# High and low parts of the activations side by side: one 512-wide matmul for two 256-wide ones

## What was changed

High and low part of an activation lie in one buffer, low first, so that for each of the 8 contraction chunks one matmul of 512 columns passes both under one stationary weight tile. Low weights still pass 256 columns, onto the high half. A tile now fills one PSUM bank with two halves that have to be added: a slab takes two banks, and the four banks hold two slabs instead of four. The sum is made on VectorE with a `tensor_reduce` (queries, FFN1) or, in the second half of U, by a copy of one half on ScalarE into `u_part` and an addition on VectorE, ahead of the Gelu. In FFN1 ScalarE no longer takes the ReLU but the copy to `hid_hi`. In both FFN products `split_lo` of odd tiles moves from GpSimd to VectorE. The first half of U keeps its 256-wide passes, and V's are untouched.

```diff
+            mlp_parts = scope.enter_context(nc.sbuf_tensor("mlp_parts", [P, DC, 2, SEQ], F32R))
+        mlp_lo, mlp_hi = mlp_parts[:, :, 0, :], mlp_parts[:, :, 1, :]
...
+        u_part = sb("u_part", [P, 2, SEQ])
...
+            h_parts = scope.enter_context(nc.sbuf_tensor("h_parts", [P, DC, 2, SEQ], F32R))
+        hT_lo, hT_hi = h_parts[:, :, 0, :], h_parts[:, :, 1, :]
...
+        def tile_by_parts_tensor(t, bank, e, parts, lo_tiles, ready=None):
+            def w(split, c):
+                return split[:, e, c * P:(c + 1) * P]
+            if ready is None:
+                for c in range(DC):
+                    nc.tensor.matmul(ps[:, bank, :], w(split_hi, c), parts[:, c, :, :].rearrange("p a n -> p (a n)"),
+                                     start=(c == 0), stop=False, skip_group_check=True)
...
+            t.eng.wait_ge(lo_made[e], lo_tiles)
+            for c in range(DC):
+                ins = nc.tensor.matmul(ps[:, bank, SEQ:2 * SEQ], w(split_lo, c), parts[:, c, 1, :],
+                                       start=False, stop=(c == DC - 1), skip_group_check=True)
+                if c == 0:
+                    ins.then_inc(hi_free, 1)
+            ins.then_inc(lo_free, 1)
+
+        def parts_sum_vector(dst, bank):
+            src = ps[:, bank:bank + 2, :].rearrange("p a (q n) -> p a n q", q=2)
+            return nc.vector.tensor_reduce(dst.rearrange("p (a n) -> p a n", a=2), src, AX, ALU.add)
...
# U, second half: TensorE
+                    t.eng.wait_ge(u_added, i * 8 + (l * 32 + j - 31))
+                    for e in range(2):
+                        tile = first_tile + 2 * j + e
+                        t.eng.wait_ge(hi_made, i * 16 + (tile + 1))
+                        tile_by_parts_tensor(t, (2 * j + e) % 4, e, h_parts, i * 8 + (tile // 2 + 1))
# ScalarE
+            def late_copy(i, j):
+                nc.scalar.activation(u_part[:, :, :], ps[:, bank:bank + 2, 0:SEQ], ACT.Copy).then_inc(u_copied, 1)
+            def late_gelu(i, j):
+                a.eng.wait_ge(u_added, i * 8 + (l * 32 + j - 29))
+                nc.scalar.activation(at(gate, i, 16 * SEQ, 2 * j * SEQ, 2 * SEQ),
+                                     u_part[:, :, :].rearrange("p a n -> p (a n)"), ACT.Gelu).then_inc(u_drained, 1)
# VectorE
+        def u_sum_vector(v, l, i, j):
+            v.eng.wait_ge(u_copied, i * 8 + (l * 32 + j + 1))
+            nc.vector.tensor_tensor(u, u, ps[:, bank:bank + 2, SEQ:2 * SEQ], ALU.add).then_inc(u_added, 1)
...
# FFN1: VectorE, a slab
+            def square(i, j):
+                v.eng.wait_ge(lo_free, i * 8 + (TILE0[f"ffn1_{l}"] + 2 * j + 4))
+                parts_sum_vector(h, 2 * (j % 2)).then_inc(mlp_drained, 1)
+                nc.vector.scalar_tensor_tensor(out=h, in0=h, scalar=0.0, in1=h, op0=ALU.max, op1=ALU.mult) \
+                    .then_inc(mlp_squared, 1)
+            def low(i, j):
+                v.eng.wait_ge(hid_hi_made, i * 4 + (l * 16 + j + 1))
+                nc.vector.tensor_tensor(lo, hid[:, j, :], hi.bitcast(F32), ALU.subtract).then_inc(hid_made, 1)
+            def hidden(i, j, first=False):
+                ffn_lo_vector(v, f"ffn1_{l}", i, j)
+                if j or not first:
+                    square(i if j else i - 1, (j - 1) % 4)
+                if j >= 2 or not first:
+                    low(i if j >= 2 else i - 1, (j - 2) % 4)
-                    nc.vector.tensor_tensor(h, h, h, ALU.mult).then_inc(mlp_squared, 1)
-                    nc.vector.tensor_copy(hi, h).then_inc(mlp_squared, 1)
-                    nc.vector.tensor_tensor(lo, h, hi.bitcast(F32), ALU.subtract).then_inc(hid_made, 1)
# split_lo of odd FFN tiles, on VectorE
+        def ffn_lo_vector(v, name, i, j):
+            tile = TILE0[name] + 2 * j + 1
+            v.eng.wait_ge(hi_made, i * 8 + (tile + 1))
+            v.eng.wait_ge(lo_free, i * 8 + (tile + 1))
+            nc.vector.tensor_tensor(split_lo[:, 1, :], ring[:, (START[name] + j) % RING, D:2 * D],
+                                    split_hi[:, 1, :].bitcast(F32), ALU.subtract).then_inc(lo_made[1], 1)
```

More of the change, by code:

```diff
@@ L220, in build @@
         slab_used = sem("slab_used")
-        hi_made, lo_made = sem("hi_made"), sem("lo_made")
+        hi_made = sem("hi_made")
+        lo_made = [sem("lo_made_even"), sem("lo_made_odd")]
         gate_lo_made = sem("gate_lo_made")
@@ L510, in norm_scalar, with norm_vector @@
                 .then_inc(scalar_steps, a.step(f"{name}.xn1"))
[L512 removed]
+        def norm_vector(v, name, gain, sc, sh, dst=hT):
             norm_first_vector(v, name)
[L514 removed]
+            norm_rest_vector(v, name, gain, sc, sh, dst)
         def norm_first_vector(v, name):
@@ L978, in build @@
         assert B.at <= 4224
-        def split_gemm_T(t, name, weights, blocks, hi, lo, nbanks=4):
+        def tile_by_parts_tensor(t, bank, e, parts, lo_tiles, ready=None):
[5 more added lines that the diff above has]
+                                     start=(c == 0), stop=False, skip_group_check=True)
+            else:
+                for n in (1, 0):
+                    for c in range(DC):
+                        ready(n, c)
+                        nc.tensor.matmul(ps[:, bank, n * SEQ:(n + 1) * SEQ], w(split_hi, c), parts[:, c, n, :],
+                                         start=(n == 1 and c == 0), stop=False, skip_group_check=True)
+            t.eng.wait_ge(lo_made[e], lo_tiles)
+            for c in range(DC):
+                ins = nc.tensor.matmul(ps[:, bank, SEQ:2 * SEQ], w(split_lo, c), parts[:, c, 1, :],
[3 more added lines that the diff above has]
+            ins.then_inc(lo_free, 1)
@@ L983, in split_gemm_T @@
+        def parts_sum_vector(dst, bank):
+            src = ps[:, bank:bank + 2, :].rearrange("p a (q n) -> p a n q", q=2)
+            return nc.vector.tensor_reduce(dst.rearrange("p (a n) -> p a n", a=2), src, AX, ALU.add)
+        def split_gemm_T(t, name, weights, blocks, parts):
             for b in range(blocks):
                 tile = TILE0[weights] + b
[L985 to L989, removed]
@@ L990, in split_gemm_T @@
-                t.eng.wait_ge(hi_made, tile + 1)
[L991 to L1001, removed]
@@ L1002, in split_gemm_T, with ready @@
-                ins.then_inc(lo_free, 1)
+                bk = b % 4
+                for mark in free[bk]:
+                    t.wait_ge(*when(mark))
+                t.eng.wait_ge(hi_made, tile + 1)
+                def ready(n, c):
+                    t.wait_ge(*when(f"{name}.{('lo', 'hi')[n]}{c}"))
+                tile_by_parts_tensor(t, bk, b % 2, parts, tile // 2 + 1, None if b else ready)
+                free[bk] = [f"{name}.out{b // 2}"]
                 if b % 2:
                     new_marks[f"{name}.full{b // 2}"] = ("L", 2 + tile + 1)
-                    free[bk] = [f"{name}.out{b // 2}"]
@@ L1036, in u_slab @@
                                              start=(part is hT_hi and c == 0), stop=False)
-                    t.eng.wait_ge(lo_made, i * 16 + (tile + 1))
+                    t.eng.wait_ge(lo_made[e], i * 8 + (tile // 2 + 1))
                     for c in range(DC):
@@ L1077, in split_hi_scalar, with split_lo_gpsimd @@
             nc.scalar.activation(split_hi[:, e, :], ring[:, slot, e * D:(e + 1) * D], ACT.Copy).then_inc(hi_made, 1)
-        def split_lo_gpsimd(g, name, i0, i1):
-            g.eng.wait_ge(lo_made, i0 * 8 + TILE0[name])
-            with g.eng.Fori(i0, i1) as i:
+        def split_lo_gpsimd(g, name, steps):
+            for e in range(2):
+                if TILE0[name]:
+                    g.eng.wait_ge(lo_made[e], TILE0[name] // 2)
+            with g.eng.Fori(0, steps) as i:
                 for j in range(4):
                     slot = (START[name] + j) % RING
-                    for e in range(2):
+                    for e in range(1 if name[0] == "f" else 2):
                         tile = TILE0[name] + 2 * j + e
@@ L1131, in drain, with late_step @@
                     .then_inc(u_drained, 1)
+            def late_copy(i, j):
+                a.eng.wait_ge(lo_free, i * 16 + (TILE0[f"u{l}"] + 2 * j + 4))
+                a.eng.wait_ge(u_drained, i * 8 + (l * 68 + j + 4))
+                bank = 2 * (j % 2)
+                nc.scalar.activation(u_part[:, :, :], ps[:, bank:bank + 2, 0:SEQ], ACT.Copy).then_inc(u_copied, 1)
[3 more added lines that the diff above has]
+                                     u_part[:, :, :].rearrange("p a n -> p (a n)"), ACT.Gelu).then_inc(u_drained, 1)
+            def late_step(i, first):
+                for j in range(8):
+                    for e in range(2):
+                        split_hi_scalar(a, f"u{l}", i, j, e, 8)
+                    if j == 0 and first:
+                        drain(i - 1, 7)
+                        continue
+                    if j >= 2 or not first:
+                        late_gelu(i if j >= 2 else i - 1, (j - 2) % 8)
+                    late_copy(i if j else i - 1, (j - 1) % 8)
```

(96 more changed lines are left out.)

29 lines of the change are left out of this document (13 added, 16 removed).

## What the kernel has to compute

```python
q = (xb @ w_q).reshape(PEER_BLOCK, PEER_HEADS, PEER_QDIM)       # 1024 -> 2048
...                                                             # top 16 of 16384 experts, per head
a = jax.nn.gelu(jnp.einsum('pd,phkd->phk', xb, u_tab[e]), approximate=False)
return jnp.einsum('phk,phkd->pd', g * a, v_tab[e])

def sq_relu_mlp(h, w1, w2):                                     # 1024 -> 4096 -> 1024
    return jnp.square(jax.nn.relu(h @ w1)) @ w2
```

## Baseline

| stage | tiles (both layers) | what the profile shows |
|---|---|---|
| PEER queries | 32 | 24 matmuls of 256 columns a tile |
| U, first half | 128 | the same; `split_lo` on GpSimd, mean 2608 ns over all stages |
| U, second half | 128 | 500 to 550 us: TensorE 50.00 of 50 us busy, VectorE 37.49, ScalarE 20.31, GpSimd 0.00 |
| V | 256 | 12 matmuls of 512 columns a tile; `split_lo` on VectorE, mean 1219 ns |
| FFN1 | 64 | 2350 to 2410 us: TensorE 59.58 of 60 us busy (515 matmuls), VectorE 53.76, ScalarE 28.05, GpSimd 60.00 |
| FFN2 | 64 | 2430 to 2490 us: TensorE 60.00 of 60 us busy (258 matmuls), VectorE 10.61, GpSimd 54.05 |

### Profiler output for the unedited kernel

One profiled execution on the slowest core, in us unless ns is written; L12 is line 12 of the kernel. 1 busy time (PEld: TensorE's weight loads), 2 busy tenths in 40 slices (PEclk: granted clock), 3 DMA queues, 4 the chain that ended last, 5 costly groups with the idle time before them and its releaser, 6 DMA issues.

```text
span 2890.1 us, 49945 instructions
## 1 busy us (share of the span) xinstructions
PE 2667.8 (92%) x17938; PEld 2259.6 (78%) x17938; DVE 1932.1 (67%) x3188; ACT 1046.9 (36%) x1501; POOL 862.4 (30%) x521
## 2 busy tenths in 40 slices
PE   5988999999999997899999999999978799878898
PEld 4458999998877874689999998778864588655886
DVE  6522996777898674519977778987744587234880
ACT  1214444333434441144444434344411143311443
POOL 2005994000000000058960000000111079610686
PEclk9989999999999998889999999999989899999899
DMA  8524555444567785144554544678857345462454
GB/s 344 205 73 146 180 183 176 161 160 162 171 228 253 258 280 190 59 160 161 180 178 162 160 164 166 221 239 276 275 214 255 108 145 183 167 232 95 136 180 142
DMA packets 147039, 536.77 MB, mean 186 GB/s; under 512 B 16720, under 2 KB 17104, under 8 KB 146144
## 3 DMA queue, kind: packets, MB, share of 16 engines
q1 hardware_dynamic: 115088, 417.08, 43.2%
q0 software_dynamic: 30528, 113.26, 11.2%
q10 hardware_dynamic: 1296, 4.72, 0.4%
HBM read 531.85 MB, written 3.15 MB: 185 GB/s over the span
## 4 chain that ended last, share of the span: by engine, by line
PE 75%; DVE 9%; issue 5%; DMA 4%; POOL 3%; ACT 2%; DVEq 0%; SPq 0%; POOLq 0%; ACTq 0%
PE ps L1399 18%; PE ps L1035 14%; PE ps L603 9%; PE ps L1039 7%; PE ps L1965 6%; PE ps L1934 4%; POOL split_lo L1090 3%; DMA ring<-in_stream 3%; PE ps L1368 2%; PE ps L578 2%; PE ps L1938 2%; PE ps L994 2%; PE ps L344 1%; DVE split_lo L1102 1%; PE ps L1509 1%
## 5 line engine op out<-in xcount | busy, mean ns | idle before, releaser
L1077 ACT ACTIVATE split_hi<-ring 128x1024 fp32r<-128x1024 f32 x672 | 707.8, 1055 | 694.5 <-PE ps L1039 446.0
L1090 POOL TENSOR_TENSOR split_lo<-ring,split_hi 128x1024 fp32r<-128x1024 f32 x288 | 746.6, 2608 | 205.7 <-ACT split_hi L1077 192.2
L1102 DVE TENSOR_TENSOR split_lo<-ring,split_hi 128x1024 fp32r<-128x1024 f32 x384 | 467.8, 1219 | 102.4 <-ACT split_hi L1077 102.4
L361 POOL DMA_DIRECT2D mod_w<-in_mod x96 | 50.8, 529 | 1147.5 <-ACT gate L1130 426.5
L1035 PE MATMUL ps<-hT_hi,split_hi 128*128 128x256 f32 x2048 | 292.5, 285 | 4.0 <-ACT split_hi L1077 4.0
L1039 PE MATMUL ps<-hT_hi,split_lo 128*128 128x256 f32 x2048 | 288.8, 284 | 3.1 <-POOL split_lo L1090 2.9
L1035 PE MATMUL ps<-hT_lo,split_hi 128*128 128x256 f32 x2048 | 287.4, 283 | 0.0
L1399 PE MATMUL ps<-split_hi,gate_hi 128*128 128x512 f32 x1024 | 282.4, 397 | 0.0
L1399 PE MATMUL ps<-split_hi,gate_lo 128*128 128x512 f32 x1024 | 275.0, 390 | 3.9 <-DVE gate_lo L1100 3.9
L1399 PE MATMUL ps<-split_lo,gate_hi 128*128 128x512 f32 x1024 | 275.4, 391 | 0.0
L1039 PEld LDWEIGHTS ps<-hT_hi,split_lo 128*128 128x128 f32 x2048 | 263.9, 192 | 6.3 <-POOL split_lo L1090 6.3
(11 more groups left out here) (297 smaller groups left out, 3701.2 us busy)
## 6 DMA issues: line engine op xcount, KB each, us to landing
ring<-in_stream SPq DMA_DIRECT2D x782, 512.0 KB, 4.1
mod_w<-in_mod POOLq DMA_DIRECT2D x96, 512.0 KB, 4.7
small<-in_mod POOLq DMA_DIRECT2D x80, 512.0 KB, 6.0
gate<-in_mod POOLq DMA_DIRECT2D x32, 512.0 KB, 9.4
gate<-in_mod ACTq DMA_DIRECT2D x8, 512.0 KB, 11.1
gate<-in_mod SPq DMA_DIRECT2D x8, 512.0 KB, 10.2
x_kept<-x POOLq DMA_DIRECT2D x2, 1024.0 KB, 4.1
gate<-x_kept POOLq DMA_DIRECT2D x2, 1024.0 KB, 8.7
```

The costliest lines, as they stand in the source:

```text
L1077: nc.scalar.activation(split_hi[:, e, :], ring[:, slot, e * D:(e + 1) * D], ACT.Copy).then_inc(hi_made, 1)
L1090: nc.gpsimd.tensor_tensor(split_lo[:, e, :], ring[:, slot, e * D:(e + 1) * D], split_hi[:, e, :].bitcast(F32), ALU.subtract).then_inc(lo_m ...
L1102: nc.vector.tensor_tensor(split_lo[:, e, :], ring[:, (START[name] + j) % RING, e * D:(e + 1) * D], split_hi[:, e, :].bitcast(F32), ALU.sub ...
```

## On the chip

Change in run time: +1.1%.

With the change the kernel takes 2935.43 us (median of 4 runs, 2932.7 to 2939.3), before it 2902.91 us in the same comparison: the ratio is 1.0113, 95% interval 1.0075 to 1.015. The change makes the kernel 33 us slower. The profiled execution of the changed kernel has a span of 2937.7 us.

What follows compares the result with a forecast made beforehand. TensorE was taken to bound every stage the change touches, with GpSimd busy all the time in FFN1. Gains of 8 (U), 1 (queries), 6 (FFN1) and 1 us (FFN2) sum to 16 us: 2887 us, range 2874 to 2900.

Steps and rivals of the forecast that it cites:

- The step that failed: FFN1: with odd remainders on VectorE (1.22 us) GpSimd's bound goes, and a tile falls from 2.80 to about 2.70 us.
- the 6 counted: FFN1: 64 tiles by 0.10 us, a gain of 6 us.
- The way to a slower kernel that the forecast named: FFN1: GpSimd and VectorE exclude each other, 6.0 us a slab against 5.6; U wins nothing; 2915 us; chance of slower 0.07.
- the gain a tile: Second half of U: wide matmuls save 0.06 us a tile, 0.10 at best.
- the added work stays off the path: U: 0.7 us more VectorE work a slab fits into over 1.5 us free and costs no time.
- the 8 us counted for U: Second half of U: 0.06 us a tile over 128 tiles, a gain of 8 us.
- The fixed cost of a matmul: What the change can win: 24 matmuls of a tile become 16, at best 0.10 us a tile by U's and V's times.
- the doubt: FFN1's narrow matmuls take 0.113 us, exactly half a wide one; part of U's extra cost may belong to its buffers.
- The queries: 32 query tiles gain 2 us, of which the last slab's slower drain on VectorE takes 1 us back.
- FFN2: FFN2 steps at 2.80 us a tile without idle time on TensorE; a gain of 1 us counted.

## Review

### Why the prediction was wrong

The forecast was 2887 us (2874 to 2900), a gain of 16 us; the kernel took 2935.43 us, 33 us more than before.

**The main cause is a loop between ScalarE and VectorE in FFN1.** The changed kernel has ScalarE copy squares to `hid_hi` ahead of the next slab's `split_hi`; the squares on VectorE stand behind the low part (the remainder) of the current slab's odd tile, and that remainder waits for `split_hi`. So two `split_hi` (1.99 us), the remainder (2.60), sum (1.21), squares (0.69) and copy (0.63) run one after another and make a slab of 7.15 us, where 5.5 us of matmuls would do. FFN1 grew from 96.4 and 98.1 us to 115.9 and 116.5, 38 us together. With the copy alone put one slab later, a slab took 5.51 us, FFN1 94.1 and 95.0 us, and the kernel 2903.86 us, 0.9987 of the kernel before.

**The step that failed.** The forecast had GpSimd as the bound of FFN1, took half of its remainders to VectorE, and let FFN1 fall from 2.80 to about 2.70 us a tile, 6 us gained. GpSimd's bound did go; it was busy for 16.95 of 50 us afterwards. But a tile took 3.58 us (7.15 a slab). The forecast compared the engines' sums of work, and did not follow the order in which two in-order engines wait for each other. The moved remainder was taken as 1.22 us of work with no place in a chain. With the copy one slab later FFN1 did gain 5.4 us over both layers, close to the 6 counted: the size was right, the path was not seen.

**Two parts of the change are needed for the loss.** With the order kept but both remainders of FFN1 back on GpSimd, a slab took 5.68 us, set by GpSimd, and the kernel 2906.88 us. Neither the wide passes, nor the sum of two halves, nor the two-slab PSUM banks cost anything within FFN1's loop there: that kernel has them all. At FFN1's end the sum of the last slab costs about 1.4 us a layer in every kernel that has it.

**The way to a slower kernel that the forecast named had half of it.** It said that GpSimd and VectorE exclude each other and gave 6.0 us a slab and 2915 us. The exclusion is real: a remainder of 1.22 us lasts 2.60 beside GpSimd and ends 1.1 us after GpSimd's operation does, so it was held back, not slowed. The Trainium skill, SBUF — State Buffer, section Who interferes with whom, states that a VectorE instruction with two SBUF inputs contends with a GpSimd instruction that reads SBUF, over a port pair that is an exclusive lock. The trace agrees. The exclusion adds 1.38 us (2.60 less 1.22) to the loop, most of the 1.6 us by which a slab exceeds its matmuls; without it the loop would be about 5.8 us (reckoned, not run). The forecast added up the work of GpSimd and VectorE; the loop goes through ScalarE, which that sum left out. And exclusion alone is harmless: with the copy one slab later the squares last 2.61 us instead of 0.69, and TensorE does not wait.

**U: the gain a tile was nearly right, that the added work stays off the path was not.** The forecast counted 0.06 us a tile; it was 0.08 (0.230 us a wide matmul against two of 0.120). From U's first matmul its last pass started 5.4 us sooner in each layer, and V began no sooner, so the 8 us counted for U did not arrive. VectorE's new sum of U's last slab stands ahead of the first routing group of V, TensorE waits 3.95 us for that, and then needs 1.46 us for 24 matmuls and 6.04 us for 32 zero ones, where it took 0.87 and 3.84 before, at a granted clock of 0.59 (1.00 before). With the group put ahead of the sum on VectorE, the stretch from U's first matmul to V's fell by 5.1 and 5.9 us, though the kernel's time (2933.55 us) does not show it beyond its scatter. The change also put the zero matmuls behind the group on TensorE, where they had stood ahead of it; what that alone costs was not run.

**The fixed cost of a matmul.** TensorE: Matmul & The Clock Gate in the Trainium skill, section Wait — 56ns, not 53.3ns?, gives a fixed cost of about 2.5 ns a matmul at full clock; by it, 8 fewer would save an estimated 8 x 2.5 ns = 0.02 us a tile. Here U saved 0.08, so the measurement decides. In FFN1 nothing was to be saved: 0.113 us for 256 columns before, 0.229 for 512 with the copy one slab later. The forecast had noted that FFN1's narrow matmuls cost just half a wide one and had doubted the gain in U for it; the doubt holds for FFN1, not for U.

**The small terms.** The queries gained 3.1 us, not 1. FFN2 gained nothing where 1 us was counted: TensorE's matmuls did not wait for GpSimd there before, and once a layer for 0.3 us after.

**Without the loop the forecast gain is still not there.** With the copy one slab later the ratio to the kernel before is 0.9987 (0.9946 to 1.0029), where 16 us would be 0.9945. What U wins is lost on the way to V in that kernel as well; no run has both repairs.

### What to carry to other kernels

When work moves from one in-order engine to another, write down the new order of each engine and follow one round through all the waits. If an instruction waits for a result of another engine, and that result itself waits for what this engine made one round earlier, everything on the way runs one after another, and the durations add up to the time of a round. A busy share below one does not show this; ScalarE was busy for 17.70 of 50 us in FFN1 and still held everything up. Put what nobody needs soon (the copy to `hid_hi`) behind what TensorE needs next, and at the seam between two stages make the next stage's first input before the last slab's clean-up: here 3.95 us of idle TensorE were followed by 2.7 us more for the same small matmuls (7.07 us from the first to V's first, 4.37 before), at a granted clock of 0.59.

### What was not expected of the hardware

- VectorE's reduction from PSUM to SBUF takes 1.21 us alone and 1.23 us while GpSimd works through, but squares from SBUF to SBUF 0.69 and up to 2.61 us. Copies from SBUF to SBUF with one input are held back as well: the copy to `hid_hi`, made by VectorE in the kernel before, took 0.43 to 2.52 us there, with a median of 2.42.
- The time of the same narrow matmul is not the same everywhere at a granted clock of 1.00: 8 of 256 columns step by 0.96 us in U and 0.91 in FFN1, and in the first FFN1 of the kernel before, blocks of 16 took 1.81 us between 2370 and 2383 us and 1.88 from 2384 us on, with no idle time between. What sets this is open; no run was spent on it.
